# A memory projection's weights get four buffers of their own, and the own rows' transposes move into the output projection

## The edit

Units 60 to 63 (`mk1`) no longer take places of the round: each gets one of four new 8 KB places (`ONCE`, slots 8 to 11), in memory that is free once a condition holds that `slot_free` names. All four conditions hold before `out0` begins. The sync engine's queue keeps its order, so these four loads stand right behind that of unit 59. ScalarE and VectorE convert units 56 to 63 in one go ahead of `y_square(1, 1)` and `y_gain(1, 1)`, where they had done 56 to 59. The two `h_turn(1, i)` stand inside the second pass of `out0` (w=0), after the 8th and the 9th of its 12 row blocks, where they had stood in `mk1`. The `h_turn(0, i)` move one row block forward in `bq0`. The round of eight places now begins at unit 64.

```diff
@@ -48,7 +48,9 @@
 PI = float(np.pi)
 SLOTS = 6
 MORE_SLOTS = 8
-WIDER = 60
+ONCE = 4
+FROM = 60
+WIDER = FROM + ONCE
 WARM = 14
 SEGMENTS = ((slice(0, 2), 0, HALF),)
 BANKS = 4
@@ -92,17 +94,23 @@
 def slot(u):
-    return u % SLOTS if u < WIDER else (u - WIDER) % MORE_SLOTS
+    return u % SLOTS if u < FROM else MORE_SLOTS + u - FROM if u < WIDER else (u - WIDER) % MORE_SLOTS
 def before(u):
-    return u - SLOTS if u < WIDER + SLOTS else u - MORE_SLOTS if u >= WIDER + MORE_SLOTS else None
+    if u < FROM:
+        return u - SLOTS
+    if u < WIDER + SLOTS:
+        return u - SLOTS - ONCE
+    return u - MORE_SLOTS if u >= WIDER + MORE_SLOTS else None
 def loads(u):
-    return u // SLOTS if u < WIDER else (WIDER // SLOTS if slot(u) < SLOTS else 0) + (u - WIDER) // MORE_SLOTS
+    if u < FROM:
+        return u // SLOTS
+    return 0 if u < WIDER else (FROM // SLOTS if slot(u) < SLOTS else 0) + (u - WIDER) // MORE_SLOTS
 def build(nc, t):
@@ -173,6 +181,8 @@
         starts = [W0 + 8 * i for i in range(SLOTS)] + [W0 + 8 * SLOTS, W0 + 8 * SLOTS + 12]
+        a1_ = W0 + 8 * SLOTS + 64
+        starts += [a1_ + 25.25 + 32 + 16, a1_ + 25.25 + 16, a1_ + 25.25 + 32 + 8, a1_ + 4]
         w_hi = [at(f"w_hi{i}", a, [P, 2, HALF], F32R) for i, a in enumerate(starts)]
         w_raw = [at(f"w_raw{i}", a + 4, [P, 2, HALF]) for i, a in enumerate(starts)]
         w_lo = [at(f"w_lo{i}", a + 4, [P, 2, HALF], F32R) for i, a in enumerate(starts)]
@@ -259,7 +269,7 @@
         s_pre, s_first, s_const = sem("s_pre"), sem("s_first"), sem("s_const")
         s_x_in = [sem(f"s_x_in{k}") for k in range(KB)]
         s_mem_in, s_memt_in, s_xt_in, s_post_in, s_out = sem("s_mem_in"), sem("s_memt_in"), sem("s_xt_in"), sem("s_post_in"), sem("s_out")
-        s_w_in = [sem(f"s_w_in{i}") for i in range(MORE_SLOTS)]
+        s_w_in = [sem(f"s_w_in{i}") for i in range(MORE_SLOTS + ONCE)]
         s_w_first, s_w_hi_half, s_w_lo_half = sem("s_w_first"), sem("s_w_hi_half"), sem("s_w_lo_half")
         s_x_first, s_xhi_half, s_xlo_half = sem("s_x_first"), sem("s_xhi_half"), sem("s_xlo_half")
         s_head, s_head_scaled = sem("s_head"), sem("s_head_scaled")
@@ -328,7 +338,15 @@
         def slot_free(eng, u):
-            if before(u) is None:
+            if u == FROM:
+                side_full(eng, ("o", 1, 1))
+            elif u == FROM + 1:
+                eng.wait_ge(s_mr, 1)
+            elif u == FROM + 2:
+                side_full(eng, ("mo", 1))
+            elif u == FROM + 3:
+                eng.wait_ge(s_mlo, 2 * KB)
+            elif before(u) is None:
                 eng.wait_ge(s_job, JOB["out0"] + 4)
             elif before(u) >= 0:
                 eng.wait_ge(*unit_freed[before(u)])
@@ -732,16 +750,16 @@
             pair("out0", OHI, OLO, {6: [o_turn(2)], 7: [o_turn(3)]}, ready=lambda k: side_taken(pe, ("oT", k // 2)), units=6,
                  order=LATE)
-            for w in (1, 0):
-                jobs([(out0_job(w, 1), win(OHI, w), win(OLO, w))], UNIT["out0"] + 6, last=(w == 0), order=LATE)
-
             def h_turn(w, i):
                 def work():
                     turn(("h", w, i), [HN[:, w, (4 * i + k) * P:(4 * i + k + 1) * P] for k in range(4)],
                          lambda: pe.wait_ge(s_hn, 2 - w))
                 return work
-            pair("mk1", MHI, MLO, {0: [h_turn(1, 0)], 1: [h_turn(1, 1)]},
+            for w in (1, 0):
+                jobs([(out0_job(w, 1), win(OHI, w), win(OLO, w))], UNIT["out0"] + 6, last=(w == 0), order=LATE,
+                     between={} if w else {7: [h_turn(1, 0)], 8: [h_turn(1, 1)]})
+            pair("mk1", MHI, MLO, {},
                  ready=lambda k: pe.wait_ge(s_mlo, KB + k + 1))
             def k_turn():
@@ -797,7 +815,7 @@
                 jobs([(JOB[name] + ch, own(BHI), own(BLO))], UNIT[name] + 4 * ch, between=between, ready=ready)
             s_, p_ = scores, p_turn
-            single("bq0", 0, {1: [h_turn(0, 0)], 2: [h_turn(0, 1)]}, ready=lambda k: pe.wait_ge(s_blo, k + 1))
+            single("bq0", 0, {0: [h_turn(0, 0)], 1: [h_turn(0, 1)]}, ready=lambda k: pe.wait_ge(s_blo, k + 1))
             pair("kv", KHI, KLO, {}, ready=lambda k: side_taken(pe, ("h", 1, k // 4), ("h", 0, k // 4)))
             single("bq1", 0, {1: [bq_turn(0)], 3: [km_turn(1, 0)], 4: [km_turn(1, 1)], 7: [k_turn]})
             single("bmq", 0, {1: [s_(0, 0)], 2: [s_(0, 1)], 4: [s_(0, 2)], 5: [s_(0, 3)], 7: [bq_turn(1)]})
@@ -1261,25 +1279,23 @@
             for w in range(2):
                 y_square(w, 0, out0_job(w, 0))
-            w_high(56, 60)
+            w_high(56, 64)
             y_square(1, 1, out0_job(1, 1))
             y_scale(1)
-            w_high(60, 61)
             h_scale(1)
-            w_high(61, 63)
             h_high(1, 0)
+            h_high(1, 1)
+            w_high(64, 66)
             y_square(0, 1, out0_job(0, 1))
             y_scale(0)
-            w_high(63, 64)
-            h_high(1, 1)
-            w_high(64, 66)
+            w_high(66, 67)
             h_scale(0)
-            w_high(66, 68)
+            w_high(67, 69)
             mem_copy(KMT, "mk1", 0)
             mem_copy(KMT, "mk1", 1)
             h_high(0, 0)
             h_high(0, 1)
-            w_high(68, 78)
+            w_high(69, 78)
             def swa_exp(ch):
@@ -1804,23 +1820,21 @@
             y_gain(0, 0)
             y_bias(1)
             y_gain(1, 0)
-            w_low(56, 60)
+            w_low(56, 64)
             y_gain(1, 1)
             add_branch(1)
-            w_low(60, 61)
             h_norm(1)
-            w_low(61, 63)
             h_low(1, 0)
+            h_low(1, 1)
+            w_low(64, 66)
             y_gain(0, 1)
             add_branch(0)
-            w_low(63, 64)
-            h_low(1, 1)
-            w_low(64, 66)
+            w_low(66, 67)
             h_norm(0)
-            w_low(66, 68)
+            w_low(67, 69)
             h_low(0, 0)
             h_low(0, 1)
-            w_low(68, 70)
+            w_low(69, 70)
             def rotary(z, tmp, w):
```

## What the kernel has to compute

```python
y = jnp.einsum('bse,ed->bsd', jnp.concatenate([o_main, o_mem], axis=-1), w_out)
h = h + rms_norm(y, post_norm_g[layer])                   # end of layer 0
k_sh, v_sh = shared_kv(h, kv_norm_g, w_kv_shared, cos, sin)   # layer 1 begins
xn = rms_norm(h, pre_norm_g[layer])
mem_n = rms_norm(mem, mem_norm_g[layer])
z = jnp.einsum('bsd,de->bse', xn, b_w_in[j])
kv = jnp.einsum('bmd,de->bme', mem_n, w_mem_kv[layer])
k, v = jnp.split(kv, 2, axis=-1)
```

## The kernel as it stood

| | |
|---|---|
| median of 3 runs | 495.83 us (494.46 to 496.53) |
| the profiled execution | 496.42 us; span of its slowest core 494.6 us |
| spans of the eight cores | 486.5 to 494.6 us |
| busy on that core | TensorE 479.0 us (97%), VectorE 335.5 (68%), ScalarE 299.6 (61%) |
| `w_hi`, one unit on ScalarE | 1055 ns, 107 of them |
| `w_lo`, one unit on VectorE | 1229 ns, 107 of them |
| TensorE's waits for `w_lo` from 330 to 400 us | 1.4 us in three waits, the longest 0.6 |
| idle before `w_hi` for a load of `mk1`, same stretch, ScalarE | 5.1 us in two waits |

### Profiler output for the unedited kernel

The page is one execution under the profiler, slowest core; times in us unless marked ns, Lnnn a source line. Parts: engine busy times, 40 slices in busy tenths (PEclk is TensorE's granted clock), DMA queues, the critical chain, the costliest instruction groups (busy, mean ns, idle before and its releaser), DMA issues.

```text
span 494.6 us, 6635 instructions; the slowest of 8 cores (486.5 to 494.6 us)
## 1 busy us (share of the span) xinstructions
PE 479.0 (97%) x2480; PEld 401.0 (81%) x2480; DVE 335.5 (68%) x540; ACT 299.6 (61%) x472; POOL 55.5 (11%) x39
## 2 busy tenths in 40 slices
PE   8997999999899999999999999999999999999995
PEld 7784899788698888888888888888877677678884
DVE  2695799837645365679544365668665998787895
ACT  4774678534472445573435686875447967658764
POOL 0000000044640000067810000000000000000000
PEclk9997999999999999999999999999999999999999
DMA  7942155100130003200236555535529778645481
GB/s 215 289 144 87 44 173 174 38 0 1 45 127 1 0 1 105 67 0 1 79 114 238 193 175 182 213 129 193 168 69 301 254 245 260 211 145 197 153 299 59
DMA packets 21362, 66.64 MB, mean 135 GB/s; under 512 B 4051, under 2 KB 4435, under 8 KB 20947
## 3 DMA queue, kind: packets, MB, share of 16 engines
q1 hardware_dynamic: 21187, 66.22, 41.5%
q10 hardware_dynamic: 144, 0.01, 0.0%
HBM read 65.69 MB, written 0.52 MB: 134 GB/s over the span
## 4 chain that ended last, share of the span: by engine, by line
PE 74%; DVE 8%; SPq 7%; ACT 5%; issue 3%; DMA 2%; DVEq 0%; ACTq 0%
PE Z L440 15%; PE Z L442 14%; PE Z L441 14%; PE S L418 4%; PE Z L461 3%; PE Z L462 3%; PE Z L463 3%; SPq L859 3%; PE S L597 2%; DVE w_lo L1371 2%; PE S L617 2%; ACT w_hi L897 2%; SPq L836 2%; PE S L761 1%; PE S L777 1%
## 5 line engine op out<-in xcount | busy, mean ns | idle before, releaser
L1371 DVE TENSOR_TENSOR w_lo<-w_raw,w_hi 128x1024 fp32r<-128x1024 f32 x107 | 128.2, 1229 | 46.0 <-ACT w_hi L897 45.8
L897 ACT ACTIVATE w_hi<-w_raw 128x1024 fp32r<-128x1024 f32 x107 | 109.0, 1055 | 36.3 <-DMA w_raw<-in_a_in 16.5
L440 PE MATMUL Z<-w_hi,XS 128*128 128x512 f32 x192 | 78.6, 409 | 2.5 <-ACT VP L1005 2.0
L442 PE MATMUL Z<-w_hi,XS 128*128 128x512 f32 x192 | 75.0, 391 | 0.0
L441 PE MATMUL Z<-w_lo,XS 128*128 128x512 f32 x192 | 74.9, 390 | 0.0
L1993 POOL TENSOR_TENSOR E<-E,T 128x512 f32<-128x512 f32 x14 | 23.2, 1656 | 189.1 <-ACT E L1017 188.7
L440 PEld LDWEIGHTS Z<-w_hi,XS 128*128 128x128 f32 x192 | 36.2, 188 | 9.7 <-ACT VP L1005 2.4
L442 PEld LDWEIGHTS Z<-w_hi,XS 128*128 128x128 f32 x192 | 36.0, 188 | 7.8
L441 PEld LDWEIGHTS Z<-w_lo,XS 128*128 128x128 f32 x192 | 36.2, 188 | 6.5 <-issue 0.2
L440 PE MATMUL Z<-w_hi,MHI 128*128 128x512 f32 x64 | 28.0, 438 | 1.1 <-DVE w_lo L1371 1.1
L1498 DVE TENSOR_TENSOR E<-CW 128x512 f32<-128x512 f32 x28 | 26.0, 970 | 0.0
(11 more groups left out here) (303 smaller groups left out, 1066.5 us busy)
## 6 DMA issues: line engine op xcount, KB each, us to landing
w_raw<-in_a_in SPq DMA_DIRECT2D x39, 512.0 KB, 3.9
w_raw<-in_b_in SPq DMA_DIRECT2D x24, 512.0 KB, 4.5
w_raw<-in_mem_kv SPq DMA_DIRECT2D x16, 512.0 KB, 4.6
w_raw<-in_a_out SPq DMA_DIRECT2D x12, 512.0 KB, 4.1
w_raw<-in_b_out SPq DMA_DIRECT2D x12, 512.0 KB, 4.7
x_raw<-in_x SPq DMA_DIRECT2D x7, 512.0 KB, 14.1
w_raw<-in_kv SPq DMA_DIRECT2D x4, 512.0 KB, 6.3
MT<-in_memt SPq DMA_DIRECT2D x1, 1024.0 KB, 4.8
```

The lines of the kernel that those rows point to most:

```text
L440: mm(bank(j), hi(k), wh, start=(n == 0), stop=False)
L442: ins = mm(bank(j), lo(k), wh, start=False, stop=end)
L897: A(w_hi[slot(u)][:, :, :], w_raw[slot(u)][:, :, :], ACT.Copy).then_inc(s_w_hi, 1)
L1371: TT(w_lo[slot(u)][:, :, :], w_raw[slot(u)][:, :, :], w_hi[slot(u)][:, :, :].bitcast(F32), ALU.subtract)\
```

## Timing with the edit

The kernel now needs 0.62% more time.

The changed kernel takes 499.38 us (median; 498.04 to 500.31), the kernel before 495.92 us beside it: a ratio of 1.0062, 95% interval 1.0034 to 1.0089. It is slower by about 3.1 us. This ratio and those of the experiments are taken against executions of the kernel before made beside each kernel, and they are not quotients of the medians given here. Executions in which one die ran at a lower clock are left out of them: none here, two of four where the transposes moved alone. The profiled execution took 498.04 us, with spans from 489.4 to 496.2 us over the cores.

A forecast was written before the change was run, and what follows sets the result against it. The prediction took TensorE to set the time around the output projection. A 3.9 us stop plus 2.8 us of clock loss less 1.5 us won back gave +5.2 us on 495.8, so 501.0 us, range 497.0 to 502.5.

The forecast's parts named there:

- The order of the queues: Moved transpose in the output projection: TensorE arrives near 372.9 us, `h_norm` ends near 376.8, so it stands still about 3.9 us.
- The clock: Behind the stop at the moved transpose: TensorE falls to the 1.2 GHz level, which loses about 2.8 us.
- What is won back: Waits for `w_lo`: 0.51 us before `mk1`, 0.6 us inside it, and slower restarts behind; about 1.5 us regained.
- The sum: Whole kernel: 3.9 + 2.8 - 1.5 = +5.2 us on 495.8, so 501.0 us.
- The other side: Four `mk1` loads land faster than in turn, stop under 3 us, full clock: 494.3 to 498.2 us; within 0.5%, chance 0.26.
- the main case: At the moved transpose: 3.9 us stop plus 2.8 us clock loss, giving 501.0 us; slower, chance 0.70.
- the two conditions: At the moved transpose: the stop stays under 3 us and the clock stays at full speed, both from faster loads.

## Afterwards

### Why the prediction was right, with its three terms mis-sized toward a slower kernel

The main cause of the slowdown: the changed kernel moves the own rows' transposes about 4 us of work forward in TensorE's queue, into the second pass of the output projection, and at the same time puts four conversions of the memory's key weights on ScalarE and VectorE ahead of the norm that these transposes need. With only these conversions put back (the first unit ahead of the norm but behind the gain and the branch sum, the other three behind the norm), the kernel took 494.15 us, 0.9945 times the kernel before (0.9908 to 0.9982), against 1.0062 (1.0034 to 1.0089) with the whole change, and of TensorE's stop of 2.27 to 4.38 us about 0.25 us was left on every core.

- **The order of the queues (right, a little too large).** The prediction followed the loads of the four units behind the last one of the output projection, through both conversions, to the gain, the sum and the norm, and found `h_norm` ready 3.9 us after TensorE needs it. The eight cores stood still for 2.27 to 4.38 us, 3.15 as the mean, the slowest core for 4.38. With the four loads issued 18 us earlier 1.68 us of stop was left as the mean, so late loads were only about half of it; the other half is the work itself, 1.17 us a unit on VectorE. The prediction counted both in one chain and did not separate them. When the loads land also tells the cores apart: ScalarE waited 1.8 to 2.0 us for the first of the four on the three cores with stops over 4 us, and at most 0.74 us on the five others. The Trainium skill, "DMA: Bandwidth & Descriptors", section "Anatomy of one DMA — SWDGE (gpsimd) path", says that a semaphore wait of a DMA happens on the issuing sequencer before the DMA is dispatched. The trace agrees: the four loads left at 356.55 us, behind one that left at 356.18 us, although their places were free; put ahead of the last six loads of the output projection in the queue, they left 0.3 us after that projection began.
- **The clock (right in kind, too large).** The prediction took 2.8 us from a stretch in which TensorE had run at 1.2 GHz for 5.7 us of work. Here the clock fell on seven of eight cores. On six of them 1.7 us of full clock was lost, on the last 3.4 us. What that costs is seen on two cores with the same stop of 2.35 us, one with a fall of the clock and one without:

```profile
369.20 1.07 PE L436 MATMUL S<-ident,HN 128*128 128x128 f32 x4 [2.35 <-DVE HN L1771]
...
369.00:371.00 2.00, 1.80 (x7) 1.61 (x8) 0.14 (x1) 0.69 (x3) 0.00 (x0) 0.57 0.68 274
371.00:373.00 2.00, 2.00 (x9) 1.66 (x8) 0.47 (x2) 2.00 (x9) 0.00 (x0) 0.58 0.00 0
```

```profile
370.08 0.66 PE L436 MATMUL S<-ident,HN 128*128 128x128 f32 x4 [2.35 <-DVE HN L1771]
...
369.00:371.00 2.00, 0.92 (x6) 0.88 (x7) 0.75 (x1) 0.43 (x3) 0.00 (x0) 1.00 0.85 305
371.00:373.00 2.00, 2.00 (x12) 1.65 (x11) 0.02 (x1) 2.00 (x9) 0.00 (x0) 1.00 0.48 184
```

  Each fence is one core of the changed kernel (3, then 5): TensorE's row for the transpose and the windows behind it. From the output projection to the shared keys core 3 took 56.96 us and core 5 55.37 us, so the fall cost 1.6 us. With 14 needless matmuls put into the stop, the clock stayed full on all cores; the stretch was 0.9 us shorter as the mean (56.95 against 57.86 us), which is within the spread of the cores. The Trainium skill, "TensorE: Matmul & The Clock Gate", Terms, reckons the penalty as the time throttled times one minus the clock's ratio; by that rule 3.4 us at one half are 1.7 us, and the 1.6 us measured agree.
- **What is won back (too small).** The prediction allowed 1.5 us, by the waits that the profile put down to `w_lo`. The part from `mk1` to the shared keys became 2.6 us shorter, transposes set aside. It had passed over two idle times, 0.21 us at the start of `bq0` and 0.41 us at that of the shared keys, that the view gives to "issue"; VectorE's rows end the needed `w_lo` just ahead of each (near 389.3 and 396.5 us, against TensorE's starts at 389.38 and 396.76 us on core 5). It also used one core: the wait inside `mk1` was 0.6 us there and 0.38 to 1.92 us over the eight, and the 0.51 us before `mk1` stood on that core alone. Behind `mk1` it expected no further gain, and there it missed one.
- **The sum.** 3.9 + 2.8 - 1.5 gave +5.2 us. The means measured, 3.15 + 1.7 - 2.6, give about +2.3 us; the stretch became 57.86 - 55.40 = 2.5 us longer as the mean (the longest of a core 59.76 us for 56.37), and the slowest core's time went up by about 3.1 us. The errors pointed the same way, toward a slower kernel, so they did not cancel. The median, 499.38 us, lies inside the range of 497.0 to 502.5 and 1.6 us under the 501.0 named as likeliest.
- **The other side.** The prediction left a chance for loads that land early, a stop under 3 us and a full clock, at up to 498.2 us. Its sum is loose: 495.8 + 3.0 - 1.5 is 497.3, and 498.2 takes the 3.9 us of the main case. Its link of the two conditions does not hold either: five of the eight cores stopped for less than 3 us, and four of these lost the clock all the same. Its direction does hold: with the loads issued early the stop was under 2 us, the clock fell on one core of eight, and the time was that of the kernel before (1.0003).

Who gives the gain of 2.6 us is less plain than it looks. The transposes moved alone, without any new place, also made the part from `mk1` to the shared keys short (17.38 against 20.74 us), presumably because TensorE's stop let VectorE catch up. With the four places and the four conversions put back that part is short almost without a stop (17.31 us). So the change does pay once these conversions stand behind, 1.9 us in this stretch (53.48 against 55.40 us). How much of that comes from the places, how much from the earlier transposes, and how much from the order of the later conversions, which stayed as the change had it, was not tried apart.

### What to carry to other kernels

When a buffer comes free early, the load and the conversion may move forward, but each queue runs in order: look at what the new early work now stands in front of, and put it behind the work for which the pacing engine waits next. Here the same four places and the same moved transposes were 0.6% slower with the conversions ahead of the gain, the sum and the norm, and 0.5% faster with them behind. Read an idle time that is put down to "issue" against the other engines' rows at the same microsecond, and take a wait from all cores, not from one.

### What the runs showed of the hardware

The granted clock fell after shorter stops of TensorE than the 3.49 us seen in the kernel before. It fell on one core after 1.89 us (loads issued early), and with the change after 2.27, 2.35 and 2.62 us, while another core with 2.35 us kept full speed. When the transposes moved alone it fell after one stop of 2.69 us and one of 2.71 us, and not after another of 2.69 us and one of 2.73 us. All the stops of 2.75 us and more, up to 4.38 us, brought the fall. So from 1.89 to 2.73 us the length of the stop alone did not decide it in these runs; what did is not shown. Needless matmuls in the stop kept the clock at 1.00 on all eight cores; whether they save time is not shown clear of the scatter (56.95 against 57.86 us for the stretch).
